# Softmax heads scheduled in pairs, and the suffix sums of a 16-head attention split in a high and a low part

**Profiler page.** How to read it: one execution, slowest core, us unless ns; L and a number is a source line. 1 busy time by engine, 2 the same in 40 slices (tenths; PEclk the granted TensorE clock), 3 DMA queues, 4 the chain that set the end, 5 groups by cost and what they waited for, 6 DMA issues and landing times.

```text
span 1918.2 us, 30272 instructions
## 1 busy us (share of the span) xinstructions
PE 1831.3 (95%) x11062; PEld 1590.1 (83%) x11062; DVE 1220.9 (64%) x1624; ACT 1080.7 (56%) x1546; POOL 87.9 (5%) x81
## 2 busy tenths in 40 slices
PE   6999988899999989999999999999999999999998
PEld 3987777688878869889979989988879997988997
DVE  5677664689989964465555665556565556446555
ACT  6555555468778746564453464455554445655443
POOL 2000000000000000010010010010010001001000
PEclk8899989899999999999998999999999999999999
DMA  8655743369989943355554555554345555335652
GB/s 328 141 167 188 257 158 101 132 233 374 371 321 373 373 158 110 132 187 185 188 172 163 180 187 188 185 175 164 119 161 193 187 186 178 120 120 179 194 182 81
DMA packets 104328, 373.67 MB, mean 195 GB/s; under 512 B 12968, under 2 KB 13552, under 8 KB 104226
## 3 DMA queue, kind: packets, MB, share of 16 engines
q1 hardware_dynamic: 101010, 362.29, 55.2%
q0 software_dynamic: 3216, 9.97, 2.2%
HBM read 369.06 MB, written 3.15 MB: 194 GB/s over the span
## 4 chain that ended last, share of the span: by engine, by line
PE 86%; DVE 5%; ACT 5%; issue 2%; DMA 1%; POOL 0%; SPq 0%; DVEq 0%; ACTq 0%; POOLq 0%
PE work L1386 53%; PE acc L1386 32%; ACT s_whi L749 2%; DVE s_wlo L756 2%; PE work L1395 2%; ACT s_xth L948 1%; DMA s_raw<-in_weights 1%; ACT s_xf L1157 1%; ACT s_arena L924 0%; DVE s_xtl L2237 0%; DVE s_h L2226 0%; ACT L924 0%; POOL s_rs L806 0%; DVE s_arena L2469 0%; DVE s_xs L2218 0%
## 5 line engine op out<-in xcount | busy, mean ns | idle before, releaser
L756 DVE TENSOR_TENSOR s_wlo<-s_raw,s_whi 128x1024 fp32r<-128x1024 f32 x666 | 802.4, 1227 | 449.8 <-ACT s_whi L749 448.9
L749 ACT CAST s_whi<-s_raw 128x1024 fp32r<-128x1024 f32 x684 | 702.3, 1050 | 484.9 <-PE work L1386 313.8
L1386 PE MATMUL work<-s_xth,s_whi 128*128 128x256 f32 x1696 | 488.5, 288 | 8.6 <-DVE s_wlo L756 5.4
L1386 PE MATMUL work<-s_xtl,s_whi 128*128 128x256 f32 x1696 | 484.0, 285 | 0.0
L1386 PE MATMUL work<-s_xth,s_wlo 128*128 128x256 f32 x1696 | 483.7, 285 | 0.0
L1386 PEld LDWEIGHTS work<-s_xth,s_whi 128*128 128x128 f32 x1696 | 329.5, 194 | 16.4 <-issue 12.4
L1386 PEld LDWEIGHTS work<-s_xtl,s_whi 128*128 128x128 f32 x1696 | 329.8, 194 | 1.3 <-issue 0.2
L1386 PEld LDWEIGHTS work<-s_xth,s_wlo 128*128 128x128 f32 x1696 | 329.5, 194 | 0.0
L1386 PE MATMUL acc<-s_whi,s_oth 128*128 128x512 f32 x768 | 300.9, 392 | 3.1 <-DVE s_otl L2183 3.1
L1386 PE MATMUL acc<-s_wlo,s_oth 128*128 128x512 f32 x768 | 299.8, 390 | 0.0
L1386 PE MATMUL acc<-s_whi,s_otl 128*128 128x512 f32 x768 | 299.7, 390 | 0.0
(11 more groups left out here) (314 smaller groups left out, 1660.1 us busy)
## 6 DMA issues: line engine op xcount, KB each, us to landing
s_raw<-in_weights SPq DMA_DIRECT2D x684, 512.0 KB, 4.3
s_gb<-in_brow POOLq DMA_DIRECT2D x12, 512.0 KB, 5.1
bias_rows<-s_arena POOLq DMA_DIRECT2D x1, 2048.0 KB, 46.8
s_h<-in_x SPq DMA_DIRECT2D x1, 1024.0 KB, 11.5
s_arena<-bias_rows POOLq DMA_DIRECT2D x2, 512.0 KB, 7.8
out<-s_h SPq DMA_DIRECT2D x2, 512.0 KB, 2.8
s_cst<-in_cst SPq DMA_DIRECT2D x1, 900.0 KB
s_arena<-bias_rows POOLq DMA_DIRECT2D x2, 256.0 KB, 5.7
```

The lines of the kernel that those rows point to most:

```text
L749: act.copy(whi[:, k % SPL, :], raw[:, k % RAW, :]).then_inc(hi_made, 1)
L756: eng.tensor_tensor(wlo[:, k % SPL, :], raw[:, k % RAW, :], whi[:, k % SPL, :].bitcast(F32), ALU.subtract)\
L1386: return pe.matmul(o, lhs, rhs, start=start, stop=stop, **kw)
```

**Starting point.**

| what | value |
|---|---|
| median of three executions | 1915.19 us (1914.06 to 1915.65) |
| profiled execution, its own time | 1919.86 us |
| its span | 1918.2 us |
| PE busy | 1831.3 us (95%) |
| DVE busy | 1220.9 us (64%) |
| ACT busy | 1080.7 us (56%) |
| weight tile cast on ACT, 128 x 1024, mean | 1050 ns |
| weight tile's low part on DVE, 128 x 1024, mean | 1227 ns |
| softmax heads, window 256 to 322 us: PE, DVE, ACT busy | 57.58, 37.95, 39.23 us, granted clock 0.95 |
| window 322 to 340 us: PE busy | 15.43 us, granted clock 0.91 |
| 16-head attention, window 725 to 770 us: PE, DVE, ACT busy | 45.00, 20.96, 29.29 us, granted clock 1.00 |
| 48 products of 256 columns in the chain at 269.98 us | 7.27 us |
| the same in the chain at 285.80 us | 6.03 us |

**Computes.**

```python
# first block, mixer: 8 softmax heads of 64, causal, one block of 256 keys, with a bias
s_own = einsum('bhqd,bhld->bhql', q_i, k_own) * scale + bias_own
p = softmax(where(dist_own >= 0, s_own, NEG)); y_a = p @ v
m = sigmoid(gate_a) * (y_a @ w_up_a) + sigmoid(gate_b) * (y_b @ w_up_b)   # y_b: gated delta rule
return m @ w_out
...
# second block, layers 0 and 3: stick-breaking attention, 16 heads of 64
z = einsum('bhqd,bhkd->bhqk', qb, k) * scale
log_beta = log_sigmoid(z)
log_1m_beta = where(mask, log_sigmoid(-z), 0.0)
suffix = cumsum(log_1m_beta, axis=3, reverse=True) - log_1m_beta
weights = where(mask, exp(log_beta + suffix), 0.0)
o = weights @ v
```

**Modification.** In the first mixer both scores of a pair of heads are issued ahead of a gate block, and both transposes behind it; `ga 3` and `dyt` come after the first two scores, and `up b 3` after the last `attend`. VectorE normalises the two heads of a pair together, after the second one's maxima. ScalarE evicts a `gb` block with its sigmoid ahead of the last of the weight casts of that step. In the 16-head attention VectorE splits each head's softplus in a high part (fp32r) and the rest; TensorE multiplies each by an fp32r copy of the triangle, over all 384 columns at once, and keeps the `neg_one` product of 128 columns in float32.

```diff
--- before.py
+++ after.py
@@ -157,18 +157,22 @@
     mods()
     block("ga", 2)
     mods()
-    block("ga", 3)
-    add("dyt", None, 2)
-    for g in range(HA + 1):
-        if g < HA:
+    for c in range(4):
+        for g in (2 * c, 2 * c + 1):
             add("score", g, 1)
-        if g > 0:
-            add("probs", g - 1, 1)
-        if g % 2 and g < HA:
-            add("tblk", ("gb", g // 2), 1, 2)
-        elif g > 0:
-            add("up", ("b", g // 2 - 1), 1, 1)
-            add("attend", g // 2 - 1, 1)
+        if c == 0:
+            block("ga", 3)
+            add("dyt", None, 2)
+        else:
+            add("attend", c - 1, 1)
+            if c < 3:
+                add("up", ("b", c - 1), 1, 1)
+        add("tblk", ("gb", c), 1, 2)
+        for g in (2 * c, 2 * c + 1):
+            add("probs", g, 1)
+    add("up", ("b", 2), 1, 1)
+    add("attend", 3, 1)
+    add("up", ("b", 3), 1, 1)
     for c in range(4):
         add("up", ("a", c), 1, 1)
     add("wout", 0, 0, 8)
@@ -580,6 +584,9 @@
         AB, LN, SPB, WX0 = (area(6144 + 1536 * i, 4, 384) for i in range(4))
         WX1 = XS[:].rearrange("p a b -> p (a b)")[:, 0:1536].rearrange("p (a b) -> p a b", a=4)
 
+        NEGR = OTh[:, 7, P:2 * P]
+        SPH, SPL2 = (x[:, 4:7, :].rearrange("p a b -> p (a b)").rearrange("p (a b) -> p a b", a=2) for x in (OTh, OTl))
+
         def weights_of(h):
             return (WX0, WX1)[h // 4 % 2][:, h % 4, :]
 
@@ -974,6 +981,10 @@
                     split.upto(s.k + s.nk + 1)
                 elif skewed(s):
                     pass
+                elif s.name == "tblk" and a[0] == "gb":
+                    split.upto(s.k + s.nk + SPL - 1)
+                    ev(u, SGB[:, 2 * a[1]:2 * a[1] + 2, :], ACT.Sigmoid, v2(u))
+                    split.upto(s.k + s.nk + SPL)
                 elif s.name in ("tblk", "nblk", "up", "nhalf"):
                     split.upto(s.k + s.nk + SPL)
                 elif s.name == "wout":
@@ -1051,8 +1062,8 @@
                         ins.then_inc(done[u % WB], 1)
                     elif kind in ("qa", "ka"):
                         ev(u, (QAT if kind == "qa" else KAT)[:, 2 * c:2 * c + 2, :], src=v2(u))
-                    elif kind in ("ga", "gb"):
-                        ev(u, (SGA if kind == "ga" else SGB)[:, 2 * c:2 * c + 2, :], ACT.Sigmoid, v2(u))
+                    elif kind == "ga":
+                        ev(u, SGA[:, 2 * c:2 * c + 2, :], ACT.Sigmoid, v2(u))
                     elif kind == "cb":
                         done_wait(act, u)
                         x_split(c, OTh)
@@ -1988,10 +1999,10 @@
                         nlogs += 1
                         pe.wait_ge(logs_ready, nlogs)
                         b, sp = ACC[:, h % 4, :], SPB[:, h % 4, :]
-                        mm(b[:, 0:S], cst("neg_ge"), sp[:, 0:S], False, True, skip_group_check=True)
                         mm(b[:, P:S], cst("neg_one"), sp[:, S:S + P], False, True, skip_group_check=True)
-                        mm(b[:, S:S + P], cst("neg_ge"), sp[:, S:S + P], False, True,
-                           skip_group_check=True).then_inc(z_full, 1)
+                        mm(b[:, 0:384], NEGR, SPH[:, h % 2, :], False, True, skip_group_check=True)
+                        mm(b[:, 0:384], NEGR, SPL2[:, h % 2, :], False, True, skip_group_check=True)\
+                            .then_inc(z_full, 1)
                 elif s.name == "mixv":
                     for x in steps:
                         if x.sb == s.sb and (x.name == "nblk" and x.arg == ("sv", 0)
@@ -2607,12 +2618,13 @@
                     dve.tensor_reduce(SS[:, 2 * g:2 * g + 1], MS_[:, g, 0:P], AX, ALU.max, negate=True)
                     tell_act(dve.tensor_reduce(SS[:, 2 * g + 1:2 * g + 2], MS_[:, g, P:384], AX, ALU.max,
                                                negate=True))
-                    hear_act()
-                    link(dve.reciprocal(RS2[:, g, :], RS2[:, g, :]))
-                    sync()
-                    dve.tensor_scalar(MP[:, g, 0:P], MP[:, g, 0:P], RS2[:, g, 0:1], None, ALU.mult)
-                    tell_pe(dve.tensor_scalar(MP[:, g, P:384], MP[:, g, P:384], RS2[:, g, 1:2], None,
-                                              ALU.mult))
+                    for g in range(2 if a % 2 else 0):
+                        hear_act()
+                        link(dve.reciprocal(RS2[:, g, :], RS2[:, g, :]))
+                        sync()
+                        dve.tensor_scalar(MP[:, g, 0:P], MP[:, g, 0:P], RS2[:, g, 0:1], None, ALU.mult)
+                        tell_pe(dve.tensor_scalar(MP[:, g, P:384], MP[:, g, P:384], RS2[:, g, 1:2], None,
+                                                  ALU.mult))
                 elif s.name == "attend":
                     ev_lo(u, OTl[:, a, :], OTh[:, a, :], bank(u)[:, 0:S])
                 elif s.name == "up":
@@ -2889,10 +2901,17 @@
                     n_hi += 2 * (FBLK - 4)
                     split.next = s.k + s.nk
                 elif s.name == "logits":
+                    if a == 0:
+                        dve.tensor_copy(NEGR, cst("neg_ge"))
                     for b in (2 * a % 4, 2 * a % 4 + 1):
                         hear_act()
-                        dve.scalar_tensor_tensor(SPB[:, b, :], ACC[:, b, 0:384], 0.0, LN[:, b, :],
-                                                 ALU.max, ALU.add).then_inc(logs_ready, 1)
+                        link(dve.scalar_tensor_tensor(SPB[:, b, :], ACC[:, b, 0:384], 0.0, LN[:, b, :],
+                                                      ALU.max, ALU.add))
+                        sync()
+                        link(dve.tensor_copy(SPH[:, b % 2, :], SPB[:, b, :]))
+                        sync()
+                        dve.tensor_tensor(SPL2[:, b % 2, :], SPB[:, b, :], SPH[:, b % 2, :].bitcast(F32),
+                                          ALU.subtract).then_inc(logs_ready, 1)
                 elif s.name == "mixv":
                     ev_lo(u, OTl[:, a, :], OTh[:, a, :], bank(u)[:, 0:S])
                 elif s.name == "tblk":
```

**Predicted.** TensorE was taken to bound the kernel in both places. 7 us from the first mixer and 10.4 us from the 16-head attention sum to 17.4 us off, giving 1897.8 us, range 1893 to 1905.

**Outcome.** Change in run time: -1.2%.

The changed kernel takes 1890.51 us (median of four, 1888.31 to 1896.13) against 1915.42 us before: a ratio of 0.9876, 95% interval 0.9853 to 0.9898, or 24.9 us less. The forecast was 1897.8 us, so it had the direction and took the gain 7.5 us too small.

The account below looks back on a forecast made before the run.

Parts of the forecast that it names:

- What bounds the kernel: First mixer and 16-head attention: TensorE bounds both, busy 45.00 us of a 45 us window in the attention.
- the low part: 16-head attention: VectorE has the rest of the split ready near 735.3 us, 1 us before the sums begin at 736.38.
- about 1 us for each attend: First mixer: attends may still wait about 1 us each for probability copies behind table load, sigmoid and cast on ScalarE.
- the 7 us forecast: First mixer: 7 us off, from covering TensorE's first and last waits and avoiding the lower clock after the first.
- its 1.2 us for the clock: First mixer: 48 products behind the 4.3 us wait took 7.27 instead of 6.03 us; 1.2 us to be regained.
- 1.2 us for a pair's sums: 16-head attention: one pair's suffix sums on TensorE fall from 1.85 to 1.2 us, 0.65 us off a pair.
- the multiplication by 16 pairs: 16-head attention: 0.65 us saved per pair, taken over 16 pairs, gives 10.4 us.

**Why the prediction was right in direction and too small in size.**

**The main cause.** Most of the gain comes from the first mixer: the scores and transposes of its softmax heads issued in pairs, with the normalisation, the sigmoid and one product moved to fit. With that part alone the kernel took 1898.45 us against 1915.37 us, 16.9 us of the whole change's 24.9 us, and in the trace the stage fell from 103.3 to 87.8 us, by 15.5 us. TensorE was the engine that set the time there and it stood waiting for 11.1 us; pairing put about six microseconds of products that depend on nothing new (256.99 to 262.85 us for the first pair) between a pair's scores and its transposes, and 2.5 us of the waits are left. The suffix sums gave 3.7 to 3.8 us in each of the two attention layers.

**What bounds the kernel: right.** It was said that TensorE bounds both stretches. VectorE had 27.5 us more work after the change, and TensorE's waits for it in the 16-head attention stayed the same (1.7 and 0.6 us in the first layer): the low part was ready 1.04 us before TensorE needed it, where the prediction had 1 us.

**The waits in the mixer: right in kind, undersized.** The prediction kept about 1 us for each attend, because the copies of the probabilities stand behind table load, sigmoid and cast on ScalarE. They cost TensorE 0.50 us at three of the four and nothing at the last. 11.1 us went to 2.5 us, 8.6 us gained; the 7 us forecast, less its 1.2 us for the clock, left 5.8 us for this. The 7 us were also less than the prediction's own terms: 11.1 us of waits and 1.2 us of clock, less 1 us for each of three or four attends, make 8.3 to 9.3 us. Nothing was named for the difference.

**The clock: the term was mis-sized and one of its places missed.** The prediction priced 1.2 us, from 48 products that took 7.27 instead of 6.03 us behind the first long wait, and nothing behind the last one. TensorE worked at a granted clock of 0.50, the 1.2 GHz level, from 269.07 to 273.3 us and again from 327.91 to 331.3 us, 7.6 us in all. In these stretches a product of 256 columns came every 0.21 us (328.26 to 331.03 us, 13 products) and at full clock every 0.12 us, so that 44% of the time is lost, an estimated 3.3 us. The 1.2 us left out the transposes and the first product behind the first wait, and the whole of the second place. After the change the clock was 1.00 in the whole stage. That a wait brings this cost with it was shown by putting one product back ahead of the last attend in the changed kernel: TensorE waited 2.9 us, ran at a clock of 0.52 for the next 3.3 us, and reached the residual update 4.4 us later, 1.5 us more than the wait. The Trainium skill, "TensorE: Matmul & The Clock Gate", section "Part 1: The HAM clock gate", describes this as a gate that drops the array to 1.2 GHz when it has been idle and opens again with activity; the rows agree on the two levels. With the sigmoid put back behind both weight casts a wait of 1.59 us was followed by 3.4 us at 0.50 once, and a second wait of the same length was not.

**Matmuls side by side: missed.** No term stood for it. Back to back with no wait between them, the scores of an even and an odd head (64 input partitions each) took 0.93 us together, where they had taken 1.80 us with the second head's weight loads held back by a wait for ScalarE; and the attend of two heads (64 output partitions each) takes about 1.1 us from start to start of the next work, where its two halves with a wait between them took 0.86 and about 0.82 us. That is 0.9 us for the first pair's scores and 0.6 us for each of three attends; the last attend, which waited for nothing between its heads before or after, fell from 1.22 to 0.88 us, 0.3 us more. Together they are 3.0 us. The Trainium skill, "TensorEngine Tiling (Array Packing)", section "Tiling Modes", states that different tiles of the array can load weights and multiply in parallel; the records agree. Moving the waits for both heads ahead of the attend in the kernel before made the first head's products free, but the kernel took 1916.07 us (a single run) against 1915.37 us, as the wait grew from 0.78 to 1.67 us: the overlap pays only where the order has also removed the wait.

These three, 8.6, 3.3 and 3.0 us, make 14.9 of the 15.5 us; 0.6 us is not assigned.

**The suffix sums: the size on TensorE was right, what reached the end was not.** 1.2 us for a pair's sums was forecast and 1.24 us was measured, from 1.85 us, so TensorE's own work fell by 16 times 0.61, 9.8 us. Of these 7.4 to 7.6 us reached the end. In each attention layer two gaps took 1.1 us back. The mix products behind the last pair waited 1.52 us where they had waited 0.91 us: they wait for ScalarE's copy of the second half of v, which comes behind a weight cast and doesn't depend on the sums, so they begin 2.83 us after the last sums' start as against 2.82 us before. And 0.51 us stood open ahead of the last logits but one, where TensorE had gone on without a gap before; the profile names nothing that ended it, and its cause stays open. The step that failed is the multiplication by 16 pairs, without a look at what stands behind the last pair of each layer.

**The sum.** 7 and 10.4 us were forecast, 15.5 and 7.4 us came. The larger miss is the mixer's 7 us: its waits were taken for 5.8 us and gave 8.6, its clock for 1.2 us and gave about 3.3, and the 3.0 us of matmuls side by side had no term. The errors, 8.5 us too little and 3.0 us too much, have opposite signs and leave 5.5 us; the forecast looks nearer than its parts were. The other 2.0 us of the 7.5 us by which it missed are in neither part and within the interval of the measured gain (about 4 us either way); 1.5 us of them may be a stretch at half clock that the last section tells of. The measured time lies 2.5 us below the range that began at 1893 us.

**What to carry to other kernels.**

Where the engine that bounds a stage stands waiting, count the stretch behind each wait too: read its granted clock, and add what the products lost there (here 44% of the time at 0.50). Order work so that every chain through other engines has a few microseconds of independent products behind its start, to the very end of the stage, and look at what stands behind the last element of a pipeline: where that waits for something else, as the mix products did here, a shortened step pays nothing there. Matmuls that use different halves of the array's rows or columns belong next to each other with all waits ahead of them.

**What the runs showed that was not expected.**

The instructions ahead of the change are the same in every kernel here, and took different times: the last product of the modulation rows began at 255.7, 255.6, 249.7, 251.0, 250.0, 250.8 and 250.1 us in the seven profiles. This early part moves a run by up to 6 us, more than several of the effects here, so a stage has to be measured from a mark at its own start, not from the program's. The first logits of the 16-head attention ran at the slow pace before the change, behind a wait of 1.7 us (products 0.21 us apart until 723.8 us), and at the full pace after, behind a wait of the same length: 1.5 us that neither part of the change explains. Of the seven profiles only two had this stretch at a clock of 0.50, for 3.4 us: the kernel before (from 720.4 us), and the changed kernel with one product put back ahead of the last attend (from 703.8 us). From the transposed scales of this first attention layer to its first residual update that kernel took 101.4 us (694.6 to 796.0), and the changed kernel 99.9 us (696.6 to 796.5), 1.5 us less. What decides whether the clock falls there isn't shown.
